# Group 0's first B/C pieces between the two halves of x, dt after all four, in a float32 trunk kernel

**Profile.** How to read it: one execution, slowest core, us unless ns; L and a number is a source line. 1 busy time by engine, 2 the same in 40 slices (tenths; PEclk the granted TensorE clock), 3 DMA queues, 4 the chain that set the end, 5 groups by cost and what they waited for, 6 DMA issues and landing times.

```text
span 2563.8 us, 34305 instructions
## 1 busy us (share of the span) xinstructions
PE 2531.7 (99%) x12081; PEld 2122.7 (83%) x12081; DVE 1481.5 (58%) x1508; ACT 1194.2 (47%) x1460; POOL 209.1 (8%) x115
## 2 busy tenths in 40 slices
PE   8999999999999999999999999999999999999999
PEld 7888888888888888888888888888888788788887
DVE  6777777775555555555555656565555455455554
ACT  5455555554444344344345545555544343343443
POOL 2323333330000000000000000000000000000000
PEclk9999999999999999999999999999999999999999
DMA  7555555655566665666666565555566556566655
GB/s 215 178 175 180 180 176 176 176 168 177 186 187 189 191 190 185 196 186 186 193 183 191 184 189 168 168 163 172 181 185 192 169 182 192 168 185 197 189 184 169
DMA packets 266586, 468.04 MB, mean 183 GB/s; under 512 B 17198, under 2 KB 50320, under 8 KB 265472
## 3 DMA queue, kind: packets, MB, share of 16 engines
q1 hardware_dynamic: 264736, 457.87, 58.4%
q0 software_dynamic: 1472, 8.79, 0.9%
q10 hardware_dynamic: 288, 0.11, 0.0%
HBM read 464.54 MB, written 2.16 MB: 182 GB/s over the span
## 4 chain that ended last, share of the span: by engine, by line
PE 88%; DVE 4%; issue 2%; DMA 2%; POOL 2%; ACT 2%; DVEq 0%; ACTq 0%; POOLq 0%; SPq 0%
PE acc L366 25%; PE acc L367 25%; PE acc L368 25%; PE aux L374 2%; PE aux L366 2%; PE aux L367 2%; PE aux L368 2%; DVE w_lo L1099 2%; DMA work<-decay_rows 1%; POOL work L1549 1%; POOL work L1547 1%; DVE work L1186 1%; ACT w_hi L745 1%; PE aux L435 1%; PE aux L434 1%
## 5 line engine op out<-in xcount | busy, mean ns | idle before, releaser
L1099 DVE TENSOR_TENSOR w_lo<-w_raw,w_hi 128x1024 fp32r<-128x1024 f32 x865 | 1126.3, 1307 | 832.2 <-ACT w_hi L745 830.6
L745 ACT ACTIVATE w_hi<-w_raw 128x1024 fp32r<-128x1024 f32 x865 | 913.2, 1060 | 1021.8 <-PE acc L368 925.0
L366 PE MATMUL acc<-w_hi,stationary 128*128 128x512 f32 x3200 | 1258.3, 393 | 3.6 <-issue 1.6
L367 PE MATMUL acc<-w_lo,stationary 128*128 128x512 f32 x3200 | 1248.2, 390 | 8.2 <-issue 8.2
L368 PE MATMUL acc<-w_hi,stationary 128*128 128x512 f32 x3200 | 1248.2, 390 | 0.0
L367 PEld LDWEIGHTS acc<-w_lo,stationary 128*128 128x128 f32 x3200 | 602.4, 188 | 130.5 <-issue 8.8
L366 PEld LDWEIGHTS acc<-w_hi,stationary 128*128 128x128 f32 x3200 | 602.0, 188 | 127.0 <-issue 3.6
L368 PEld LDWEIGHTS acc<-w_hi,stationary 128*128 128x128 f32 x3200 | 601.9, 188 | 126.3
L1493 POOL TENSOR_TENSOR small<-small 128x2 f32<-128x2 f32 (+2 forms) x22 | 38.3, 1744 | 1206.2 <-DVE small L1109 1206.2
L366 PE MATMUL aux<-w_hi,stationary 128*128 128x256 f32 (+1 forms) x384 | 123.8, 322 | 3.4 <-DVE w_lo L1099 3.4
L368 PE MATMUL aux<-w_hi,stationary 128*128 128x256 f32 (+1 forms) x384 | 122.2, 318 | 0.0
(11 more groups left out here) (173 smaller groups left out, 931.7 us busy)
## 6 DMA issues: line engine op xcount, KB each, us to landing
w_raw<-in_w_up SPq DMA_DIRECT2D x256, 512.0 KB
w_raw<-in_w_down SPq DMA_DIRECT2D x256, 512.0 KB
w_raw<-in_ssm_w_in SPq DMA_DIRECT2D x129, 512.0 KB
w_raw<-in_ssm_w_out SPq DMA_DIRECT2D x64, 512.0 KB
w_raw<-in_w_kv SPq DMA_DIRECT2D x64, 512.0 KB
w_raw<-in_ssm_w_in SPq DMA_DIRECT2D x64, 256.0 KB
w_raw<-in_w_q SPq DMA_DIRECT2D x32, 512.0 KB
w_raw<-in_w_o SPq DMA_DIRECT2D x32, 512.0 KB
```

The lines of the kernel that those rows point to most:

```text
L366: pe.matmul(o, xh, hi[:, k], start=start, stop=False)
L367: pe.matmul(o, xh, lo[:, k], start=False, stop=False)
L745: a.activation(whi[:, s, :], raw[:, s, :], ACT.Copy).then_inc(sem("hi_made"), 1)
L1099: v.tensor_tensor(wlo[:, s, :], raw[:, s, :], whi[:, s, :].bitcast(F32), ALU.subtract).then_inc(sem("lo_made"), 1)
```

**Old kernel.**

| what | value |
|---|---|
| median of 3 runs | 2561.91 us (2558.6 to 2566.35) |
| span of the profiled execution | 2563.8 us, the execution's own time isn't listed apart from it |
| PE busy | 2531.7 us, 99% of the span |
| DVE / ACT / POOL busy | 58% / 47% / 8% |
| mean granted TensorE clock | 0.996 |
| PE waits for x | 1.3 us and 4.4 us |
| ACT copy of one piece to w_hi (L745) | 1060 ns mean |

**Reference program.**

```python
def mamba2_mixer(h, w_in, conv_w, conv_b, dt_bias, a_log, d_skip, out_norm_w, w_out):
    zxbcdt = h @ w_in                       # h is rms_norm(x), 256 x 2048
    z = zxbcdt[..., :D_INNER]
    xbc = zxbcdt[..., D_INNER:D_INNER + CONV_DIM]
    dt = zxbcdt[..., D_INNER + CONV_DIM:]   # 64 heads
    xbc = jax.nn.silu(causal_depthwise_conv(xbc, conv_w, conv_b))
    ...                                     # split xbc into xs, bm, cm
    dt = jax.nn.softplus((dt + dt_bias).astype(jnp.float32))
    a = -jnp.exp(a_log.astype(jnp.float32))
    y = ssd_scan(xs * dt[..., None].astype(xs.dtype), dt * a, bm, cm)   # decays are made from dt * a
    y = y + xs * d_skip[:, None].astype(xs.dtype)
    y = gated_group_rms_norm(y.reshape(b, s, D_INNER), z, out_norm_w)
    return y @ w_out
```

**Patch.** The load order becomes x0, x1, BC0, BC1, x2, x3, BC2, BC3, dt, dt bias, parameter rows. TensorE multiplies BC0 and BC1 between turning x1 and turning x2, multiplies BC2 and BC3 after turning x3, and only then forms the dt product. The dt and parameter transposes move from after piece 1 to after piece 5 of group 0, the decay matmuls from after piece 6 to after piece 12, and the small steps of ScalarE and VectorE that hang on them move with them.

```diff
@@ load order (SyncE)
-            for n in range(4):
-                sp.dma_start(h[:, :, n * NB:(n + 1) * NB], ...).then_inc(sem(f"x_in{n}"), 16)
-                if n == 1:
-                    load(Pos(0), 0, (w_in[:, :, 2 * INNER + 2 * GROUPS * P:],))
-            sp.dma_start(dtb, ...).then_inc(sem("dtb_in"), 16)
+            for n in range(2):
+                x_block(n)
+            for j in range(2):
+                bc_piece(Pos(0), j, j, 0)
+            for n in range(2, 4):
+                x_block(n)
+            for j in range(2, 4):
+                bc_piece(Pos(0), j, j, 0)
...
+            load(Pos(0), DT_PIECE, (w_in[:, :, 2 * INNER + 2 * GROUPS * P:],))
+            sp.dma_start(dtb, ...).then_inc(sem("dtb_in"), 16)
+            param_rows()
+            group(0)
@@ TensorE
-        x_banks = (acc[1], aux[0], aux[1], acc[0])
+        x_banks = (acc[0], acc[1], aux[1], acc[0])
...
+            def first_bc(j):
+                pe.wait_ge(sem("x_split"), j + 1)
+                piece(Pos(0), j, aux[0], 2 * P, RA + 4 * j, j == 0, j == 3)
-            for i in range(4):
+            for i in range(2):
                 turn_x(i)
+            for j in range(2):
+                first_bc(j)
+            for i in range(2, 4):
+                turn_x(i)
+            for j in range(2, 4):
+                first_bc(j)
             for i in range(4):
                 mm = dt_product(i)
...
-                    if j == 1 and first:
+                    if j == 5 and first:
                         turn_dt_and_params()
-                    if j == 6 and first:
+                    if j == 12 and first:
                         pe.wait_ge(sem("par_made"), 2)
                         decays()
@@ ScalarE, after split_hi of x block i
-                if i == 1:
-                    hi(Pos(0), 0)
+                if i % 2 == 1:
+                    hi(Pos(0), i - 1)
+                    hi(Pos(0), i)
@@ ScalarE, start(j) of group 0
-                    a.wait_ge(sem("w_used"), 1)          # dtT, was at j == 1
+                if j == 6:
+                    a.wait_ge(sem("w_used"), DT_PIECE + 1)
-                if j == 3:                                # wait dt_abs
+                if j == 8:
-                if j == 4:                                # wait par_turned, copy params
+                if j == 7:
-                if j == 11:                               # wait lam_summed
+                if j == 14:
-                if j == 8:                                # wait decays_ready, copy rows and columns
+                if j == 13:
@@ VectorE, after split_lo of x block i
-                if i == 1:
-                    lo(Pos(0), 0)
+                if i % 2 == 1:
+                    lo(Pos(0), i - 1)
+                    lo(Pos(0), i)
+            FIRST_STEPS = {4: (1,), 7: (2,), 8: (3,), 9: (4,), 10: (5, 6), 11: (7,), 12: (8,), 15: (12,)}
```

More of the change, by code:

```diff
@@ L45 @@
 IN0 = 1
+DT_PIECE = 4
 OUT0 = IN0 + GROUPS * PER_GROUP
@@ L282, in _, with bc_piece, x_block @@
             w_in = ssm_w_in[0].rearrange("(k p) n -> p k n", p=P)
-            for n in range(4):
+            def bc_piece(pos, off, j, g):
+                load(pos, off, [w_in[:, 4 * j:4 * j + 4, one(g * P + (2 * INNER + i * GROUPS * P), P)] for i in range(2)])
+            def x_block(n):
                 sp.dma_start(h[:, :, n * NB:(n + 1) * NB], x_v[:, :, n * NB:(n + 1) * NB]).then_inc(sem(f"x_in{n}"), 16)
-                if n == 1:
-                    load(Pos(0), 0, (w_in[:, :, 2 * INNER + 2 * GROUPS * P:],))
-            sp.dma_start(dtb, ssm_dt_bias.to_broadcast([P, HEADS])).then_inc(sem("dtb_in"), 16)
+            for n in range(2):
[6 more added lines that the diff above has]
+                bc_piece(Pos(0), j, j, 0)
             def param_rows():
@@ L297, in param_rows, with group @@
                     c += n
-            def group(g, first=False):
+            def group(g):
                 pos = Pos(IN0, g, PER_GROUP)
[L301 to L304, removed]
+                if not isinstance(g, int):
+                    for j in range(4):
+                        bc_piece(pos, j, j, g)
                 blocks(pos, 4, w_in, g * GC + INNER, 8)
                 blocks(pos, 12, w_in, g * GC, 8)
-            group(0, True)
+            load(Pos(0), DT_PIECE, (w_in[:, :, 2 * INNER + 2 * GROUPS * P:],))
+            sp.dma_start(dtb, ssm_dt_bias.to_broadcast([P, HEADS])).then_inc(sem("dtb_in"), 16)
+            param_rows()
+            group(0)
             with sp.Fori(1, GROUPS) as g:
@@ L383, in turn_x @@
                 pe.wait_ge(sem(f"x_in{i}"), 16)
+                if i == 0:
+                    pe.wait_ge(sem("norm_made"), 1)
                 if i == 3:
-                    pe.wait_ge(sem("norm_made"), 1)
+                    pe.wait_ge(sem("x_split"), 1)
                 transposes(to_channels(x_banks[i]), lambda c, t: h[:, t, (4 * i + c) * P:(4 * i + c + 1) * P]).then_inc(sem("x_turned"), 1)
             def dt_product(i):
-                pe.wait_ge(sem("lo_made"), 1)
-                pe.wait_ge(sem("x_split"), i + 1)
+                pe.wait_ge(sem("lo_made"), DT_PIECE + 1)
                 o = acc[1][0:HEADS, 0, 0:SEQ]
+                s = Pos(0).slot(DT_PIECE)
                 for k in range(4 * i, 4 * i + 4):
-                    wh, wl = (v[:, 0, k * HEADS:(k + 1) * HEADS] for v in (whi, wlo))
+                    wh, wl = (v[:, s, k * HEADS:(k + 1) * HEADS] for v in (whi, wlo))
                     pe.matmul(o, wh, st[:, RA + k, 0, :], start=k == 0, stop=False)
@@ L470, in group @@
                     if j < 4:
-                        piece(pos, j, aux[0], 2 * P, RA + 4 * j, j == 0, j == 3)
+                        if not first:
+                            piece(pos, j, aux[0], 2 * P, RA + 4 * j, j == 0, j == 3)
                     elif j < 12:
@@ L772, in start @@
                     x_squares(0)
+                    hi(Pos(0), DT_PIECE)
                 if j == 1:
                     x_squares(1)
-                    a.wait_ge(sem("w_used"), 1)
+                if j == 6:
+                    a.wait_ge(sem("w_used"), DT_PIECE + 1)
                     a.activation(dtT[0:HEADS, :], acc[1][0:HEADS, 0, 0:SEQ], ACT.Copy).then_inc(sem("dtT_made"), 1)
@@ L835, in group @@
                 for j in range(PER_GROUP):
-                    hi(pos, j)
+                    if not first or j > 3:
+                        hi(pos, j)
                     if first:
@@ L1240, in group @@
                 for j in range(PER_GROUP):
-                    lo(pos, j)
+                    if not first or j > 3:
+                        lo(pos, j)
+                    elif j == 0:
+                        lo(Pos(0), DT_PIECE)
                     if not first:
@@ L1254, in group @@
                     if first:
-                        start(j)
+                        for step in FIRST_STEPS.get(j, ()):
+                            start(step)
             group(0, True)
```

**Outcome.** The kernel now needs 0.70% more time.

The changed kernel takes 2578.68 us (median of three runs, 2578.21 to 2581.51) against 2560.78 us for the kernel before on the same chips. The ratio is 1.0070, 95% interval 1.0053 to 1.0087, which is 17.9 us slower (13.6 to 22.3). A fourth run of it, at 3660.57 us with a granted clock of 0.651, was a slow one and is left out; counted in, it makes the median 2580.10. The profiled execution took 2581.51 us beside a span of 2579.9 us.

A forecast was written before the change was run, and what follows sets the result against it. TensorE was taken to bound the whole kernel, busy 99% of the span. Four added waits, 5.2 + 1.5 + 2.1 + 1 = 9.8 us, with the x2 wait unchanged, gave 2572 us, range 2563 to 2580.

The forecast's parts named there:

- four new waits of TensorE: Waits in group 0 and the start of group 1, summed as 5.2 + 1.5 + 2.1 + 1 = 9.8 us more.
- The wait for x2 stays as long as it was: At the start, BC0 needs x1's splits and a low copy, so starts near 14 us; 4.4 us wait stays.
- BC2 cannot start once x3 is turned: At the start, BC2 awaits a 6.1 us chain of splits and low copy, about 0.9 hidden: 5.2 us.
- The B/C read behind the parameter copies: After piece 5, TensorE awaits ScalarE's parameter copies (about 0.6) and B/C read (0.8): 1.5 us.
- the x read behind the decays: After piece 12, ScalarE awaits the decays, then has 4.8 us of work against TensorE's 2.7 us piece: 2.1 us.
- The exponential in group 1 behind the masks holds up a high copy: In group 1, the exponential behind the late masks delays a high copy on ScalarE: 1 us.
- The lateness of the masks: The masks, finished at 70.45 us before, were to come about 18 us later.

**Why the prediction was right in direction and short by half.**

The prediction was 10 us slower, 2572 us, as the sum of four new waits of TensorE. The measured slowdown is 17.9 us by the ratio (13.6 to 22.3), with a median of 2578.68, close under the upper end of the range of 2563 to 2580. In the trace it is 21.7 us at the B/C transposes of group 1. The main cause is the late decays. With the decay matmuls moved from after piece 6 to after piece 12 of group 0 in the kernel before, and nothing else of the change, the kernel took 10.0 us more. Brought back to after piece 9 in the changed kernel they gave back 10.5 us of the trace's 21.7 (5.6 us by the ratios of whole runs). The start order costs most of the rest: with all of x turned before B/C in the changed kernel, 6.4 us of the trace came back (3.5 by the ratios), and with both put back the kernel was 4.9 us (2.6 to 7.4) slower than before.

Two things were missing from the sum: the slow clock behind the waits, and a wait of 5.15 us at the start of group 1, where GpSimd's multiplies stretch VectorE's low copies (the subtractions that make `w_lo`). The steps one by one:

- **The wait for x2 stays as long as it was.** Held. TensorE multiplies BC0 in its place, but BC0 needs x1's splits and its own low copy and started at 14.08 us after a wait of 4.58; x2 was turned at 13.82 after 4.38. VectorE, which ended the wait, was no earlier than the transfer of x2 had been.
- **BC2 cannot start once x3 is turned, 5.2 us.** Held as a wait: 5.27 us. The chain of one split on ScalarE, two on VectorE and one low copy was read rightly from the rows. What was left out is the clock: in the 4.5 us behind the wait the granted clock was 0.57 (0.50 is the 1.2 GHz level), and the stretch up to group 0's B/C transposes lost 1.7 us beyond the waits. With all of x turned first there was no such wait, and the clock was 1.00 over the B/C pieces. The Trainium skill, TensorE: Matmul & The Clock Gate, Part 1, says that the throttled clock is the default and that activity releases it; these traces agree, with 0.50 reached inside the idle stretches of 5.15 and 5.27 us, and 1.00 again from 34 and 112 us on, after matmuls had run since 29.54 and 106.66.
- **The B/C read behind the parameter copies, 1.5 us, and the x read behind the decays, 2.1 us.** The read of B/C on ScalarE stood behind the parameter copies, and the read of x behind the decays. Held as waits: 1.40 and 1.52 us (the 0.6 and 0.8 us that the first was added up from give 1.4). The first was again followed by a low clock, 0.66 from 50 to 55 us, and between group 0's B/C and x transposes 1.7 us were lost beyond the second wait.
- **The exponential in group 1 behind the masks holds up a high copy, 1 us.** This is the term of the sum that was far too small: between group 0's x transposes and group 1's B/C transposes 9.8 us were lost. Waits were 6.6 of that (1.17, 0.30 and 5.15), the rest is mostly the slow clock behind the last one. The masks (GpSimd's work on the decays) were late and ScalarE was held, as forecast: 6.13 us for the first exponential and 3.51 for the second, and the wait behind the held high copy was 1.17 us. What was not asked is what GpSimd does next. Its multiplies followed at 97.2 us for 8.3 us, just when VectorE had to make the second B/C piece of group 1 with no lead. That low copy took 5.54 us in place of 1.2, as it came to its end only 1.1 us behind the end of the second multiply, and TensorE waited 5.15 us for it. With GpSimd's multiplies cut to two columns and the masks as late, the copy fell to 1.23 us, the wait of 5.15 went, and the stretch lost 2.4 us instead of 9.8. So 7.4 us of the 9.8 hang on that overlap. The other 2.4 (waits of 1.17 and 0.30 in the changed kernel) were not taken apart. Their low copies were late because ScalarE was held, and stretched too, to 2.66 and 3.42 us beside the work on the masks. TensorE was free at 93.85 us; by an estimate from these rows the first copy, started at 92.31 and unstretched at 1.2 us, would have been ready at about 93.5, so it took both to make that wait.
- The lateness of the masks was put at 18 us. With the decays alone moved to after piece 12 they were 17.0 us late (87.49 against 70.45 us); in the changed kernel they were 26.8 us late (97.22), as the start comes on top.

The kernel before had the same stretched subtractions and paid nothing. Its timeline of DVE:

```profile
57.30 15.36 DVE L1099 TENSOR_TENSOR w_lo<-w_raw,w_hi 128x1024 fp32r<-128x1024 f32 x5
...
83.66 5.05 DVE L1099 TENSOR_TENSOR w_lo<-w_raw,w_hi 128x1024 fp32r<-128x1024 f32 x1 [0.51 <-ACT w_hi L745]
```

and of POOL:

```profile
79.47 8.15 POOL L1561 TENSOR_TENSOR work<-work 128x2048 f32<-128x2048 f32 x1 [3.76 <-ACT work L801]
```

Four of the five copies from 57.30 took 2.9 to 4.7 us while GpSimd made the masks, and the one at 83.66 took 5.05 us beside its multiply. They were for pieces that TensorE did not need yet: it was busy without a break from 60 to 90 us. The Trainium skill, GPSIMD Engine Reference, Specifications, says that GpSimd's SBUF interfaces are shared with VectorE, with contention where a VectorE instruction has two SBUF inputs. The low copy has two, and the trace agrees with 5.54 us against 1.21. The traces also show how long such a copy takes: in all seven profiles each stretched low copy between 50 and 112 us, 27 in all, ended 1.1 us behind the end of the GpSimd instruction that it met, which is close to its time alone. So it costs the rest of that instruction, and not a fixed factor.

About 5 to 6 us remain with both put back. x2 is turned 3.3 us later (17.14 against 13.82 us), with two B/C pieces before it in the queue where one piece for dt stood. The B/C read stands behind the parameter copies with the later parameter turn (a wait of 1.39 us), and TensorE waits 1.51 us for VectorE's dt steps ahead of the decays. None of these was tried alone, so the shares are read from the waits and not shown by a run.

**What to carry to other kernels.**

A filler moved into a gap pays only if the engine that ends the gap is the one it relieves: here the transfer of x2 ended the old gap, but the filler needed VectorE's splits of x1, which were done no earlier, and the dt product that had covered the later splits was moved away. When a chain is moved later, follow it past the first wait to whatever it starts on other engines, and ask how far ahead the feeding engines are at that moment; 8 us of GpSimd multiplies were free where the feeding engines were two or three pieces ahead, and cost 7.4 us of the trace without that lead. A timeline that merges equal instructions can hide the one that matters: the two low copies from 101.06 us stand there as one row of 6.68 us, which reads like 3.3 us each, and were one of 5.54 and one of 1.21. A wait of 5 us on TensorE also has to be priced with the clock behind it, about 2 us here.

**What the runs showed of the hardware that was not expected.**

- Waits of 5.15 and 5.27 us were each followed by matmuls at the lower clock (0.57 over 4.5 us behind the 5.27, 0.51 over 6 us from 106 us behind the 5.15). Short waits went either way: the 1.40 us wait ahead of group 0's B/C transposes was followed by 0.66 from 50 to 55 us in all three kernels that turn x3 after BC1, and the same wait of 1.39 us by 1.00 in both that turn all of x first. The 1.52 us wait at the x transposes of the changed kernel left the clock at 1.00 too. What decides it is open.
- The row of the granted clock can miss a slow stretch. With all of x turned first the eight transposes behind the 8.00 us wait took 1.97 us under a row that says 1.00; eight such transposes took 1.03 us in the changed kernel, where the row says 1.00 as well.
- A subtraction of 128x1024 float32 with both inputs in SBUF took 1.2 us alone, 1.9 to 4.7 us beside GpSimd's shorter instructions, and 5.05 to 5.65 us beside its longest multiply of float32 tiles. It ended 1.1 us behind the end of the GpSimd instruction each time: 60.20 and 63.55 us behind 59.12 and 62.45 in the kernel before, 106.60 behind 105.52 in the changed one. VectorE's convolution steps, which read one input from PSUM (128x255, 0.47 us each), kept their time beside it.
- TensorE waits 5 to 10 us in the last MLP of every profile for nothing that the profile names, which limits how well two single spans can be compared.
